# Rounded inputs of each group kept in DRAM between the memory stage and the stick-breaking stage

### What does this kernel compute?

```python
u = _rmsnorm(h, pre_norm_w[i])
proj = u @ w_in[i]
sb_q, sb_k, sb_v, sb_z, ml_q, ml_k, ml_v, ml_o, ml_z, ml_i, ml_f = _split_cols(proj)
y_sb = _stick_breaking_attention(heads(sb_q), heads(sb_k), heads(sb_v))
y_sb = _head_rmsnorm(y_sb, sb_norm_w[i], SB_HEADS) * silu(sb_z)
ml_q, ml_k = split(silu(_causal_conv([ml_q, ml_k])))
y_ml = _mlstm_chunkwise(ml_q, ml_k, ml_v, ml_i + ml_i_bias[i], ml_f + ml_f_bias[i])
y_ml = _head_rmsnorm(sigmoid(ml_o) * y_ml, ml_norm_w[i], ML_HEADS) * silu(ml_z)
h = h + _rmsnorm(concat(y_sb, y_ml) @ w_out[i], post_norm_w[i])
h = h + sigmoid(h @ ple_w_gate[i] + ple_b_gate[i]) * (p[i] @ ple_w_up[i])
```

### What was edited?

After a group has been split in the memory stage, SyncE stores both parts to a DRAM tensor of the core's own, `u_kept` (2 x 1 MB per group). For the stick-breaking stage the two parts are loaded from there straight into `u_hi` and `u_lo`; the raw group isn't loaded again, and the casts and subtractions of these 8 preps are gone. The preps of the memory stage and the last one (the core's own tokens) stay.

```diff
--- before.py
+++ after.py
@@ -221,6 +221,16 @@
     return (n - 1) % 2
 
 
+def from_dram(n):
+
+    return 1 + GROUPS <= n <= 2 * GROUPS
+
+
+def preps_made(n):
+
+    return n if n <= GROUPS else n - GROUPS
+
+
 def prep_needed(j):
 
     job = JOBS[j]
@@ -373,6 +383,7 @@
     post_norm_w = dram("post_norm_w", [1, D_MODEL])
     ple_b_gate = dram("ple_b_gate", [1, D_MODEL])
     out = dram("out", [OWN, D_MODEL], "ExternalOutput")
+    u_kept = dram("u_kept", [GROUPS, 2, P, KT * GT], "Internal")
 
     ctx = ExitStack()
 
@@ -567,6 +578,7 @@
     gate_raw_loaded = [S[f"gate_raw_loaded{n}"] for n in range(4)]
     rows_loaded = [S[f"rows_loaded{s}"] for s in range(ROW_BUFS)]
     own_loaded = [S[f"own_loaded{s}"] for s in range(2)]
+    u_stored, u_loaded = ([sem(f"{name}{s}") for s in range(2)] for name in ("u_stored", "u_loaded"))
 
     block = ctx.enter_context(nc.Block())
 
@@ -639,9 +651,24 @@
 
         def load_stage(n):
             sp.wait_ge(S["own_lo_done"], PREP_PIECES)
-            until(sp, S["u_lo_done"], PREP_PIECES * (n - 1))
+            until(sp, S["u_lo_done"], PREP_PIECES * (preps_made(n) - 1))
             src = x_own_only if PREPS[n][0] == "own" else x_groups[PREPS[n][1]]
             sp.dma_start(stage_g[:], src.rearrange("p (k n) -> p k n", k=KT)).then_inc(S["stage_loaded"], 16)
+
+        def store_group(n):
+
+            g, s = PREPS[n][1], prep_buffer(n)
+            sp.wait_ge(S["u_lo_done"], PREP_PIECES * n)
+            for part, u in enumerate((u_hi, u_lo)):
+                sp.dma_start(u_kept[g, part].rearrange("p (k n) -> p k n", k=KT), u[:, s, :, :].bitcast(F32)).then_inc(u_stored[s], 16)
+
+        def load_group(n):
+
+            g, s = PREPS[n][1], prep_buffer(n)
+            sp.wait_ge(S["job_done"], prep_last_job(n - 2) + 1)
+            sp.wait_ge(u_stored[s], 32 * (GROUPS // 2))
+            for part, u in enumerate((u_hi, u_lo)):
+                sp.dma_start(u[:, s, :, :].bitcast(F32), u_kept[g, part].rearrange("p (k n) -> p k n", k=KT)).then_inc(u_loaded[s], 16)
 
         def load_raw(n, halves=range(2)):
             tile = w_tiles[n].rearrange("p (k n) -> p k n", k=KT)
@@ -666,9 +693,13 @@
             sp.dma_start(gate_raw[n][:], w_tiles[W_GATE + n].rearrange("p (k n) -> p k n", k=KT)).then_inc(gate_raw_loaded[n], 16)
 
 
-        stage_at = {9: [2]}
-        for n in range(3, len(PREPS)):
+        stage_at, store_at, load_at = {9: [2]}, {}, {}
+        for n in [*range(3, GROUPS + 1), len(PREPS) - 1]:
             stage_at.setdefault(PREP_AT[n - 1] + PREP_PIECES, []).append(n)
+        for n in range(1, GROUPS + 1):
+            store_at[9 if n == 1 else PREP_AT[n] + PREP_PIECES] = n
+        for n in range(1 + GROUPS, 2 * GROUPS + 1):
+            load_at[JOBS[prep_last_job(n - 2)]["end"] + 1] = n
 
         sp.dma_start(vec[:], vectors).then_inc(S["vec_loaded"], 16)
         load_own(0)
@@ -703,6 +734,10 @@
                 load_rows(4 + 2 * ROWS_AT[t])
             for n in stage_at.get(t, []):
                 load_stage(n)
+            if t in store_at:
+                store_group(store_at[t])
+            if t in load_at:
+                load_group(load_at[t])
             if t == T_TAIL:
                 sp.wait_ge(freed["dve"], JOBS[job_of("sbk", g=GROUPS - 1, p=3)]["freed"][1])
                 sp.dma_start(norm_bc[:], norm_w.broadcast_to([P, D_MODEL])).then_inc(S["norm_loaded"], 16)
@@ -784,6 +819,9 @@
                     elif needed is not None and prep_first_job(needed) == j:
                         if needed == len(PREPS) - 1:
                             pe.wait_ge(S["u_lo_own"], k // 2 + 1)
+                        elif needed > GROUPS:
+                            if k == 0:
+                                pe.wait_ge(u_loaded[prep_buffer(needed)], 32 * ((needed - GROUPS - 1) // 2 + 1))
                         elif needed > 0:
                             pe.wait_ge(S["u_lo_done"], PREP_PIECES * (needed - 1) + k // 2 + 1)
                     if kind == "out" and k == KT // 2:
@@ -1031,9 +1069,11 @@
             if n == 0:
                 act.wait_ge(own_loaded[piece // 2], 16)
             else:
-                act.wait_ge(S["stage_loaded"], 16 * n)
+                act.wait_ge(S["stage_loaded"], 16 * preps_made(n))
             if n >= 3:
                 act.wait_ge(S["job_done"], prep_last_job(n - 2) + 1)
+            if 3 <= n <= GROUPS:
+                act.wait_ge(u_stored[prep_buffer(n)], 32 * ((n - 1) // 2))
             if PREPS[n][0] in ("own_halo", "own"):
                 for k in range(2 * piece, 2 * piece + 2):
                     op = nc.scalar.activation(prep_target(n, 0)[:, k, :], prep_source(n)[:, k, :], ACT.Copy, scale=pre_w[:, k:k + 1])
@@ -1299,7 +1339,7 @@
                 queries_high(t - T_ML - 3)
             for n, at in PREP_AT.items():
                 for piece in range(PREP_PIECES):
-                    if n > 0 and at + piece == t:
+                    if n > 0 and at + piece == t and not from_dram(n):
                         prep_high(n, piece)
             if t == T_TAIL + 5:
                 act.wait_ge(freed["act"], JOBS[job_of("zo", n=1, t=1)]["freed"][1])
@@ -1386,14 +1426,14 @@
                                     ALU.mult).then_inc(S["zs_done"], 1)
 
         def prep_low_own(n, piece):
-            dve.wait_ge(S["u_hi_done"], PREP_PIECES * n + piece + 1)
+            dve.wait_ge(S["u_hi_done"], PREP_PIECES * preps_made(n) + piece + 1)
             for k in range(2 * piece, 2 * piece + 2):
                 op = nc.vector.scalar_tensor_tensor(out=prep_target(n, 1)[:, k, :], in0=prep_source(n)[:, k, :], scalar=pre_w[:, k:k + 1],
                                                     in1=prep_target(n, 0)[:, k, :].bitcast(F32), op0=ALU.mult, op1=ALU.subtract)
             op.then_inc(S["own_lo_done"] if n == 0 else S["u_lo_own"], 1)
 
         def prep_low(n, piece):
-            dve.wait_ge(S["u_hi_done"], PREP_PIECES * n + piece + 1)
+            dve.wait_ge(S["u_hi_done"], PREP_PIECES * preps_made(n) + piece + 1)
             ks = slice(2 * piece, 2 * piece + 2)
             nc.vector.tensor_tensor(prep_target(n, 1)[:, ks, :], stage_g[:, ks, :], prep_target(n, 0)[:, ks, :].bitcast(F32),
                                     ALU.subtract).then_inc(S["u_lo_done"], 1)
```

### Where does the old version spend its time?

How to read it: one execution, slowest core, us unless ns; L and a number is a source line. 1 busy time by engine, 2 the same in 40 slices (tenths; PEclk the granted TensorE clock), 3 DMA queues, 4 the chain that set the end, 5 groups by cost and what they waited for, 6 DMA issues and landing times.

```text
span 721.6 us, 16404 instructions; the slowest of 8 cores (714.6 to 721.6 us)
## 1 busy us (share of the span) xinstructions
PE 658.6 (91%) x4835; PEld 622.3 (86%) x4835; DVE 539.4 (75%) x1469; ACT 405.4 (56%) x871; POOL 96.9 (13%) x138
## 2 busy tenths in 40 slices
PE   2876899999999999968989989999999999999887
PEld 2876799999999999957978869798989989998887
DVE  3487888888787878898678788787767657768374
ACT  4587553535445453664466666676654455687641
POOL 1400102020202021011000011011100000034440
PEclk9999899999999999998989999999999999999999
DMA  8993323030303101350101010010110117435901
GB/s 227 279 300 121 113 65 117 2 118 3 118 9 110 59 2 59 118 176 0 60 1 58 3 58 2 15 46 9 53 59 2 59 30 234 140 124 189 294 30 60
DMA packets 17733, 63.58 MB, mean 88 GB/s; under 512 B 2992, under 2 KB 5424, under 8 KB 14960
## 3 DMA queue, kind: packets, MB, share of 16 engines
q1 hardware_dynamic: 17648, 62.54, 27.2%
HBM read 60.43 MB, written 1.05 MB: 85 GB/s over the span
## 4 chain that ended last, share of the span: by engine, by line
PE 34%; DVE 25%; issue 18%; ACT 10%; DMA 8%; DVEq 2%; SPq 2%; ACTq 1%; POOL 0%; POOLq 0%
PE proj L797 25%; DMA gate_raw<-w_tiles 3%; DVE conv_out L1488 3%; DVE acc L1632 3%; DMA x_in<-x_own_rows 2%; DMA stage_g<-x_groups 2%; DVE sp_f L1654 2%; DVE pml L1618 2%; ACT u_hi L1042 2%; PE bank L861 2%; DVE conv_in L1429 1%; ACT lb L1198 1%; PE bank L887 1%; DVE w_lo L597 1%; PE bank L914 1%
## 5 line engine op out<-in xcount | busy, mean ns | idle before, releaser
L797 PE MATMUL proj<-w_hi,u_lo 128*128 128x256 f32 (+2 forms) x592 | 191.2, 323 | 3.5 <-ACT res L1118 2.4
L797 PE MATMUL proj<-w_hi,u_hi 128*128 128x256 f32 (+2 forms) x592 | 184.1, 311 | 0.0
L797 PE MATMUL proj<-w_lo,u_hi 128*128 128x256 f32 (+2 forms) x592 | 184.1, 311 | 0.0
L797 PE MATMUL proj<-u_hi,w_lo 128*128 128x256 f32 x512 | 150.3, 294 | 5.8 <-DVE conv_in L1429 3.9
L797 PE MATMUL proj<-u_lo,w_hi 128*128 128x256 f32 x512 | 146.5, 286 | 0.0
L797 PE MATMUL proj<-u_hi,w_hi 128*128 128x256 f32 x512 | 146.3, 286 | 0.0
L797 PEld LDWEIGHTS proj<-w_hi,u_lo 128*128 128x128 f32 x592 | 115.8, 196 | 8.7 <-issue 3.9
L797 PEld LDWEIGHTS proj<-w_hi,u_hi 128*128 128x128 f32 x592 | 115.2, 195 | 5.4
L797 PEld LDWEIGHTS proj<-w_lo,u_hi 128*128 128x128 f32 x592 | 115.6, 195 | 4.3
L797 PEld LDWEIGHTS proj<-u_hi,w_lo 128*128 128x128 f32 x512 | 100.2, 196 | 6.4 <-issue 6.3
L797 PEld LDWEIGHTS proj<-u_lo,w_hi 128*128 128x128 f32 x512 | 99.9, 195 | 0.1
(11 more groups left out here) (218 smaller groups left out, 1380.6 us busy)
## 6 DMA issues: line engine op xcount, KB each, us to landing
w_in<-w_tiles SPq DMA_DIRECT2D x46, 512.0 KB, 6.3
stage_g<-x_groups SPq DMA_DIRECT2D x16, 1024.0 KB, 5.0
x_in<-x_rows SPq DMA_DIRECT2D x16, 512.0 KB, 4.3
gate_raw<-w_tiles SPq DMA_DIRECT2D x4, 1024.0 KB, 18.7
stage<-x_own_t SPq DMA_DIRECT2D x2, 640.0 KB, 8.2
x_in<-x_own_rows SPq DMA_DIRECT2D x2, 512.0 KB, 15.1
stage_g<-x_own_only SPq DMA_DIRECT2D x1, 1024.0 KB, 4.9
x_res<-x_own_rows SPq DMA_DIRECT2D x1, 1024.0 KB, 12.3
```

What stands on the lines that cost most here:

```text
L797: mm = pe.matmul(o, stationary(a, k), moving(b, k), start=(k == 0 and i == 0), stop=(k == depth - 1 and i == 2))
```

### How long did it take before?

| | before |
|---|---|
| median of 3 runs | 722.59 us (721.64 to 727.12) |
| profiled execution | 723.14 us |
| its span, slowest core (3) | 721.6 us (cores 714.6 to 721.6) |
| TensorE busy | 658.6 us, 91% |
| VectorE busy | 539.4 us, 75% |
| ScalarE busy | 405.4 us, 56% |
| GpSimd busy | 96.9 us, 13% |
| DMA queue of SyncE | 62.54 MB, 27.2% of 16 engines |
| HBM read, written | 60.43 MB, 1.05 MB |
| granted TensorE clock, cores | 0.964 to 0.988 |

### What was predicted before the run?

The prediction took TensorE to be nearly the limit already. From 722.6 us it subtracted 5 (idle time) and 2 (clock) and added 1 (change of stages), giving 716.6 us, range 711.5 to 722.8.

### Did it help?

Change in run time: -3.0%.

The changed kernel takes 701.74 us (median of 4 runs, 701.01 to 703.74) against 722.50 us: a ratio of 0.9704, 95% interval 0.9676 to 0.9732, so 2.7 to 3.2% faster. The last matmul starts 19.7 us earlier.

What follows compares the result with a forecast made beforehand.

Steps and rivals of the forecast that it cites:

- Where the gain lies: Stick-breaking stage: gain available between about 300 and 440 us; the later half can give almost nothing.
- The step that failed: From 260 to 440 us: about a third of TensorE's roughly 15.7 us idle time, 5 us, is taken back.
- Most of that is hidden by TensorE: VectorE's queue loses about 1.1 us waiting plus 0.75 us work per piece, mostly without shortening the kernel.
- The clock: From 320 to 380 us: granted clock 0.89, about 6.6 us lost; 2 us returned by denser work, uncertain.
- The transfers: Added stores and loads: about 10 us each way per group, mostly hidden.
- The 1 us charged to the change of stages: Around the change of stages: last store, first load and weights queue behind each other, costing 1 us.
- the way to slower: Stick-breaking stage start: last store and first load delay weight tiles, costing some 8 us; total about 730 us.

### Why was the prediction wrong?

The prediction was 716.6 us, with a range down to 711.5; the kernel took 701.7 us. It had the direction, the place and the name of the wait, and gave it less than a third of its size.

The main cause of the gain: in the stick-breaking stage VectorE had its subtraction for `u_lo` queued ahead of the softplus step, and that subtraction waited for a cast (`u_hi`) that stood last in ScalarE's share of the slot. ScalarE in turn began the next slot by waiting for the softplus step, which closes a ring of waits. So a softplus step waited for all that ScalarE did in the slot before it, and TensorE waited for both engines. Reading both parts from DRAM took the join away. That it was the join is shown without any transfer: with the subtraction moved behind the softplus step, and all the work still on the engines, the stretch from matmul 2400 to 3600 fell from 193.1 to 178.3 us (177.3 with the whole change), and the kernel took 708.1 us. With the cast moved to the head of the slot instead, that stretch took 180.0 us. With the cast left on ScalarE and only the subtraction replaced by a load, 177.2; with the subtraction left on VectorE (two slots later) and only the cast replaced, 177.8. The change of stages, ahead of that stretch, gave another 3 to 4 us: with only its two groups loaded from DRAM it became 3.9 us shorter, and the stretch behind it 0.7 us.

Point by point:

- **Where the gain lies.** The prediction put it between about 300 and 440 us and left almost nothing for the later half of the stage. Right in the main: by the starts of the same matmuls in both traces, 13.3 of the 19.7 us had been gained by matmul 2850 (430.0 us before), 3.1 more by matmul 3150 (475.7 us), and 1.8 from there to matmul 3600. Over eight softplus steps at a time the gain on core 3 was 7.2, 4.8, 3.3, 0.6 and 0.4 us.
- **The step that failed: about a third of TensorE's idle time, 5 us, comes back.** What came back was 15.8 us from matmul 2400 to 3600 alone. Two errors are in it. First, TensorE's idle time is not the room. (Of the 15.7 us counted, 5.0 even lay from 260 to 320 us, where the memory stage was still running.) Between matmul 2100 and 3600 on core 3 it fell by 10.8 us, from 17.3 to 6.5, and the stretch became 19.8 us shorter. The rest was booked as busy: outside the spells of low clock a matmul took 149.9 ns on average before and 145.9 after, 5.9 us over 1500 matmuls, and the matmuls that began within such spells give another 3.0 us (61 of them at 216.9 ns before, 16 at 211.4 ns after, each above the average outside). Busy time of weight loads gave a warning, 49.4 us of 60 from 380 to 440 us against 55.7 of matmuls. The Trainium skill, page "Perfetto Trace Analysis", section "Identifying the Most-Contended Engine", says that matmul busy time doesn't show how close TensorE is to its roofline, and names the busy share of weight loads as a measure to use instead; the trace agrees.
- **The same step, its second error.** "Most of that is hidden by TensorE" was said of the 1.1 us that VectorE waited for each piece. The wait had been read as time in a queue with room to spare. It stood inside the ring that set the length of the slot: softplus step to softplus step 5.24 us before, 3.78 after, in the slot looked at. The rival thought, that the amount of work removed (44 us on two engines) is what counts, would have gone wrong as well: with only the subtraction moved, VectorE and ScalarE had 150.7 and 123.8 us of work in a window of 178 us, against 152.3 and 123.8 in one of 194 us before.
- **The clock.** The prediction counted 2 us as given back, from a clock granted at 0.89 from 320 to 380 us. The time spent at the lower of the two levels (1.2 GHz) did shrink, on core 3 between matmul 2100 and 3600 from 13.7 to 3.4 us. From matmul 2400 on this was worth nothing: before the change all eight cores needed the same 193.0 to 193.1 us up to matmul 3600, with none, 3.4 or 6.8 us at the lower level. Around the change of stages it counted: from matmul 2100 to 2400 the cores of the changed kernel took 48.2, 49.2 and 50.8 us with none, 3.4 and 6.8 us at the lower level. Before, the five cores with one spell of 6.8 us there took 53.1 to 53.2 us, the three with spells of 3.4 us 51.7 to 51.8. So about 1.5 us of the gain at the change of stages goes with the clock, close to the 2 us. On core 3 before, the clock fell at 336.6 us, after TensorE had been busy for only 6.35 and 8.36 of the 10 us from 310 and from 320 us. That less waiting kept it up after the change is likely, and not shown.
- **The transfers.** 10 us each way per group was near for the stores (9.8 and 11.3 us from issue to landing for 1 MB each, in pairs, on core 1; 10.2 and 12.5 on core 3) and somewhat high for the loads (5.6 and 7.9 us; 6.9 and 9.4 on core 3). Mostly hidden was right: the memory stage lost 0.4 us for 16.8 MB written on each core. The 1 us charged to the change of stages didn't appear, that stretch (matmul 2100 to 2400) gained 3.1 us; and the way to slower, weights that come late behind the last store and the first load, didn't happen.
- **The change of stages.** The two preps there were given no gain of their own. With these two groups alone from DRAM the stretch became 3.9 us shorter; by each core's own time it took 49.2 us, as with the whole change, against 53.1 before (medians). About 1.5 us of that goes with the clock, as said. Whether the rest is their work (VectorE was busy for 45.1 of 52 us there) or again an order was not tried and stays open.

### What carries over to other kernels?

An operation of low urgency in the queue of one engine that waits for an operation at the end of another engine's queue joins the two queues: everything behind it waits for everything ahead of its input. Look for it where a short instruction has a regular idle gap ahead of it and a step of the ring right behind it, and try first to move it behind that step, or its producer to the head of the slot: here a line moved gave 14.8 of the 15.8 us that a detour through DRAM gave in the same stretch. To size such a gain, take the length of the slot, ring step to ring step, before and without the wait, not the idle time of the engine that waits in the end. Then look for the next limit, slot by slot. The 1.46 us of the slot looked at, over the 16 slots of the first four groups with a piece of splitting in them, would make 23 us (an estimate); 15.8 us came: the first eight softplus steps gained 7.2 us, but each of the next three eights took about 36 us with the whole change, with TensorE busy for 176.3 of 177 us.

### What did the runs show of the hardware?

- The same matmuls took 228.9 us of busy time where TensorE waited often, and 220.0 us where it waited little (core 3, matmul 2100 to 3600). Of these 9 us, 3.0 lie in spells of lower clock; the rest is matmuls that are shown 4 ns longer on average at the full clock.
- Spells at the lower clock (1.2 GHz) cost no time in the stick-breaking stage before the change, where other engines set the pace: 193.0 to 193.1 us on all eight cores, with none to 6.8 us of them. Around the change of stages, with both parts from DRAM, 3.4 us of them went with 1.0 us and 6.8 us with 2.6 us more time.
- Writing to DRAM took longer from issue to landing than reading the same 1 MB back, 9.8 and 11.3 us against 5.6 and 7.9 us on core 1 (10.2 and 12.5 against 6.9 and 9.4 on core 3). The Trainium skill, page "Perfetto Trace Analysis", section "DMA Instruction — HWDGE (DVE, Sync)", says that a transfer's semaphore is updated only after its last write is confirmed, and that this can take surprisingly long when the target is HBM. The order of the two numbers agrees; the stores also shared the queue with other loads, so the runs don't separate the two.
- With 16.8 MB more written by each of the eight cores at once, the memory stage became 0.4 us longer. Over the whole span the slowest core moved 124 instead of 85 GB/s.
